# Bias and router loads on ScalarE's queue, six expert chunks ahead of the routing, and another order of the last sums

### Which function is being tuned?

```python
def memory_cross_attention(h, m, w_q, w_kv, w_o):
    ...
    p = jax.nn.softmax(scores, axis=-1).astype(v.dtype)
    o = jnp.einsum('bhsm,bmhd->bshd', p, v).reshape(b, s, d)
    return o @ w_o

def moe_ffn(h, w_router, b_router, w1, b1, w2, b2):     # h: 512 x 1024
    logits = (hf @ w_router + b_router).astype(jnp.float32)
    top_val, top_idx = lax.top_k(logits, TOP_K)          # 4 of 32
    gates = jax.nn.softmax(top_val, axis=-1)
    ...
    def expert_block(args):
        e, tok, g = args
        gu = hf[tok] @ w1[e] + b1[e]                     # 1024 x 2048
        gate = jnp.minimum(gu[:, :D_FF], SWIGLU_LIMIT)
        up = jnp.clip(gu[:, D_FF:], -SWIGLU_LIMIT, SWIGLU_LIMIT)
        act = (up + 1.0) * gate * jax.nn.sigmoid(SWIGLU_ALPHA * gate)
        return (act @ w2[e] + b2[e]) * g[:, None]        # 1024 x 1024
    ...

# the end of the second block
x = x + memory_cross_attention(...)
x = x + moe_ffn(rmsnorm_2(x, g_ffn[l]), ...)
return rmsnorm_2(x, g_final)
```

### Which lines change?

- The loads of the bias rows, the router's weights and the router's bias go on ScalarE's queue, after its early part of the last pass, and wait for other work than before; the bias rows lie elsewhere. The order within them is reversed.
- GpSimd's split works in place on 32-row parts where it worked on all 96 rows through a spare buffer: the third and fourth operations become two copies of 32 rows and a subtraction of 32 rows.
- Units 2 and 3 of the last projection get buffers of their own (7 and 8). Six chunks of the first expert, not three, are issued ahead of the barrier, at other points of SyncE's program, and the slots are used in another order.
- The logits of the first three tiles are computed before the last tile's rows are transposed; after the barrier only the last tile's are left.
- The first expert's row list is written before the experts' positions are worked out.
- At the end VectorE adds eleven gathered pairs and TensorE five; four pairs, not five, stand ahead of the last expert's second elementwise step. TensorE's sums of tiles 0 and 1 are added ahead of the last but one expert's rows, those of tiles 2 and 3 after them.

```diff
-        o = 11552
-        bexp = X[0:3 * NE, o:o + 3 * D]
-        o += 3 * D
-        bh = region(o, 3 * D // 2).bitcast(BF16)[0:3 * NE, :]
-        o += 3 * D // 2
+        bexp = X[0:3 * NE, 0:3 * D]
...
-        po = steps("pool", ["hi", "r1", "mid", "r2", "lo", "midc"])
-
-        def router_loads(sp):
-            sp.wait_ge(*when("pe", ("pool", LAST, 3)))
-            sp.dma_start(wr[:, :, :], t["w_router_2"][0].rearrange("(k p) e -> p k e", p=P)).then_inc(late_in, 16)
-            sp.dma_start(br[:, :], t["b_router_2"][0:1, :].to_broadcast([P, NE])).then_inc(late_in, 16)
+        po = steps("pool", ["hi", "r1", "mid1", "mid2", "r2", "lo"])
+
+        def router_loads(eng):
+            eng.wait_ge(*when("pe", ("ssum", LAST)))
+            eng.wait_ge(*when("pool", ("less", LAST, 3)))
             for i in range(3):
-                sp.dma_start(bexp[i * NE:(i + 1) * NE, :], t["b_expert"][:, :]).then_inc(late_in, 16)
+                eng.dma_start(bexp[i * NE:(i + 1) * NE, :], t["b_expert"][:, :]).then_inc(late_in, 16)
+            eng.dma_start(wr[:, :, :], t["w_router_2"][0].rearrange("(k p) e -> p k e", p=P)).then_inc(late_in, 16)
+            eng.dma_start(br[:, :], t["b_router_2"][0:1, :].to_broadcast([P, NE])).then_inc(late_in, 16)
...
+            second, third = slice(NE, 2 * NE), slice(2 * NE, 3 * NE)
             B = bexp
             eng.wait_ge(late_in, r_at)
             eng.tensor_copy(b3[:, :], B).then_inc(pool_done, 1)
             eng.wait_ge(pool_done, po["hi"])
             eng.tensor_tensor(B, B, b3[:, :], ALU.subtract).then_inc(pool_done, 1)
             eng.wait_ge(pool_done, po["r1"])
-            eng.tensor_copy(bh, B).then_inc(pool_done, 1)
-            eng.wait_ge(pool_done, po["mid"])
-            eng.tensor_tensor(B, B, bh, ALU.subtract).then_inc(pool_done, 1)
+            eng.tensor_copy(b3[second, :], B[second, :]).then_inc(pool_done, 1)
+            eng.tensor_copy(b3[third, :], B[third, :]).then_inc(pool_done, 1)
+            eng.wait_ge(pool_done, po["mid2"])
+            eng.tensor_tensor(B[third, :], B[third, :], b3[third, :], ALU.subtract).then_inc(pool_done, 1)
             eng.wait_ge(pool_done, po["r2"])
-            eng.tensor_copy(b3[2 * NE:3 * NE, :], B[2 * NE:3 * NE, :]).then_inc(pool_done, 1)
-            eng.tensor_copy(b3[NE:2 * NE, :], bh[NE:2 * NE, :]).then_inc(pool_done, 1)
+            eng.tensor_copy(b3[third, :], B[third, :]).then_inc(pool_done, 1)
...
-                    wring[2][:, 0:MU], wring[2][:, MU:2 * MU], region(12288, MU)]
+                    wring[2][:, 0:MU], wring[2][:, MU:2 * MU], region(12288, MU), region(2 * D, MU), words[:, 0:MU]]
...
-        buf_of = [(0, 1, 6)[j % 3] if j < THIRD else j % 2 if j < DURING else (0, 1, 2, 3, 4, 5)[(j - DURING) % 6] for j in range(len(unit_order) - 4)] + [3, 2, 3, 2]
+        buf_of = [(0, 1, 6)[j % 3] if j < THIRD else j % 2 if j < DURING else (0, 1, 2, 3, 4, 5)[(j - DURING) % 6] for j in range(len(unit_order) - 4)] + [3, 2, 7, 8]
...
+        AHEAD_W = 6
+        SLOTS = (1, 8, 7, 0, 2, 3, 4, 6, 5)
...
-        pel += unit_labels("mo", [s], range(2, 4)) + turned_labels("n4", s)
+        pel += unit_labels("mo", [s], range(2, 4)) + [("logits", s)] + turned_labels("n4", s)
...
+            def first_chunk(sp, i):
+                sp.dma_start(arena[:, SLOTS[i] * CHUNK:(SLOTS[i] + 1) * CHUNK], t["expert_w"][i, :, :]).then_inc(w_loaded[SLOTS[i]], 16)
...
-                else:
+                elif unit_at[unit][0] < 7:
                     sp.wait_ge(row_added, NT * GK)
...
                 if unit == ("mq", LAST, 3):
                     sp.wait_ge(*when("pe", ("ssum", LAST)))
+                    sp.wait_ge(*when("dve", ("sn", LAST, 3)))
+                    first_chunk(sp, 0)
+                if unit == ("mo", LAST, 1):
                     sp.wait_ge(*when("pool", ("less", LAST, 3)))
-                    router_loads(sp)
-                if unit == ("mo", LAST, 1):
+                    first_chunk(sp, 1)
+                    sp.wait_ge(*when("pe", ("sc", LAST, 1)))
+                    sp.wait_ge(rows_filled, 16 * fills)
+                    first_chunk(sp, 2)
+                    sp.wait_ge(pool_done, po["lo"])
+                if unit == ("mo", LAST, 2):
                     sp.wait_ge(*when("pe", ("mo", 1, 3)))
-                    for i in range(AHEAD_W):
-                        sp.dma_start(wring[i], t["expert_w"][i, :, :]).then_inc(w_loaded[i], 16)
+            for i in range(3, 5):
+                first_chunk(sp, i)
+            sp.wait_ge(*when("pe", ("mo", LAST, 1)))
+            first_chunk(sp, 5)
             for s in range(PASSES):
                 store_rows(s)
-            sp.wait_ge(rows_filled, 16 * fills)
             sp.wait_ge(moe_rows_out, 64)
...
+        def router_logits(tiles):
+            for k in range(KD):
+                for tt in tiles:
+                    mm = nc.tensor.matmul(bank[tt * NE:(tt + 1) * NE, placed_in["logits", LAST], 0:P], wr[:, k, :], aT[:, k, tt * P:(tt + 1) * P],
+                                          start=k == 0, stop=k == KD - 1, skip_group_check=True)
+            return mm
...
+            eng.wait_ge(late_in, r_at)
+            for s2 in TOGETHER:
+                eng.wait_ge(*when("dve", ("n4o", s2, len(TILES[s2]) - 1, 1)))
+            begin(eng, ("logits", s))
+            router_logits(range(TILES[s][0])).then_inc(mid_pe, did("pe", ("logits", s)))
             yield from mid_turn(eng, "n4", s, row_part(rows2[s]))
...
             yield from early_act(eng, s)
+            router_loads(eng)
             yield from mid_square(eng, "n3", s, rows_of_h(s), each_row(rows2[s], s), [[when("dve", ("o2", s, 3))]], 1)
...
             for kind in ("pt", "ov"):
                 yield from copies_act(eng, kind, s)
+            eng.wait_ge(pool_done, po["lo"])
             for s2 in range(PASSES):
                 yield from mid_square(eng, "n4", s2, rows_of_h(s2), each_row(rows2[s2], s2), [[when("dve", ("mo", s2, 3))], []], 1)
...
-        ON_PE = 3
-        summed = range(ON_PE * EK, NPAIR)
+        ON_DVE = 11
+        summed = range(ON_DVE, NPAIR)
...
-        BEFORE_CLIP, BEFORE_ACT = 2, 5
-        end_dv = steps("dve", [("add", tt, k) for tt in range(ON_PE) for k in range(EK)] + [("prev", tt) for tt in range(NT)]
-                       + [x for a in range(0, NT, 2) for x in [("last", a), ("last", a + 1), ("rstd", a), ("scale", a), ("rstd", a + 1), ("scale", a + 1)]])
+        BEFORE_CLIP, BEFORE_ACT = 2, 4
+        end_dv = steps("dve", [("add", i // EK, i % EK) for i in range(ON_DVE)] + [("last", tt) for tt in range(2)] + [("prev", tt) for tt in range(NT)]
+                       + [x for tt in range(2) for x in (("rstd", tt), ("scale", tt))] + [("last", tt) for tt in range(2, NT)]
+                       + [x for tt in range(2, NT) for x in (("rstd", tt), ("scale", tt))])
+        FULL = [("prev", 0), ("prev", 1), ("last", 2), ("last", 3)]
...
-                    if i == 5:
-                        sp.wait_ge(pool_done, po["midc"])
-                    if i == 7:
-                        sp.wait_ge(rows_in, 16)
...
-                    for c in (range(AHEAD_W, 6) if s == 0 else (0, 1, 3, 4, 5) if s == 1 else range(6)):
+                    for c in (() if s == 0 else (0, 1, 3, 4, 5) if s == 1 else range(6)):
...
-                eng.wait_ge(late_in, r_at)
-                for k in range(KD):
-                    for tt in range(NT):
-                        mm = nc.tensor.matmul(bank[tt * NE:(tt + 1) * NE, 0, 0:P], wr[:, k, :], aT[:, k, tt * P:(tt + 1) * P],
-                                              start=k == 0, stop=k == KD - 1, skip_group_check=True)
-                mm.then_inc(pe_done, 1)
+                router_logits(TILES[LAST]).then_inc(pe_done, 1)
...
-                gathered(ON_PE, range(2))
                 eng.wait_ge(act_done, ac["lasthot_T"])
                 eng.wait_ge(y_out[0], n + (FINAL + 1))
                 eng.sem_inc(pe_turn, 1)
-                of_last(0, True)
-                of_last(1, True)
-                gathered(ON_PE, range(2, EK))
+                for tt in range(2):
+                    of_last(tt, True)
                 eng.wait_ge(y_out[1], seconds[FINAL])
-                of_last(2, True)
-                of_last(ON_PE, False)
+                for tt in range(2, NT):
+                    gathered(range(max(tt * EK, ON_DVE), (tt + 1) * EK))
+                    of_last(tt, False)
...
                 for tt in range(NT):
-                    eng.wait_ge(dve_done, end_dv["last", tt])
+                    eng.wait_ge(dve_done, end_dv[FULL[tt]])
                     nc.scalar.activation(result[tt], h[:, tt, :], ACT.Square, accum_out=stat[:, tt:tt + 1])\
...
                 cnt = bank[:, 2, 0:NE]
                 V(nc.vector.scalar_tensor_tensor(out=key, in0=cnt, scalar=float(NE), in1=const("rev"), op0=ALU.mult, op1=ALU.add))
                 V(nc.vector.tensor_copy(cntf, cnt))
```

(57 more changed lines are left out.)

### Where does the old version spend its time?

The page is one execution under the profiler, slowest core; times in us unless marked ns, Lnnn a source line. Parts: engine busy times, 40 slices in busy tenths (PEclk is TensorE's granted clock), DMA queues, the critical chain, the costliest instruction groups (busy, mean ns, idle before and its releaser), DMA issues. The chain is left out here.

```text
span 2947.2 us, 35212 instructions
## 1 busy us (share of the span) xinstructions
PE 2392.0 (81%) x13267; PEld 1134.8 (39%) x13267; DVE 1397.8 (47%) x3100; ACT 867.6 (29%) x2618; POOL 720.9 (24%) x659
## 2 busy tenths in 40 slices
PE   8998897675435695566678999699999999999997
PEld 4444442242001362124335787433333333333332
DVE  3967777767778766654655433531111111111114
ACT  1143334544455546532632341101000100001101
POOL 0313444333434345532643011100000000000002
PEclk9999998786656898587878999799999999999998
DMA  4349999999999999999999767899999999999997
GB/s 180 107 152 379 406 406 399 420 415 419 418 421 397 408 414 397 413 417 413 413 420 412 283 243 213 320 387 409 421 411 404 420 412 406 412 421 410 412 414 286
DMA packets 150508, 1098.49 MB, mean 373 GB/s; under 512 B 19049, under 2 KB 26473, under 8 KB 50912
## 3 DMA queue, kind: packets, MB, share of 16 engines
q0 software_dynamic: 79808, 553.52, 46.1%
q1 hardware_dynamic: 62112, 531.15, 45.0%
q10 hardware_dynamic: 8416, 11.54, 1.1%
HBM read 1069.70 MB, written 31.33 MB: 374 GB/s over the span
## 5 line engine op out<-in xcount | busy, mean ns | idle before, releaser
L2432 PE MATMUL banks<-arena,spare 128*32 128x512 f32 (+1 forms) x2048 | 478.1, 776 | 427.9 <-ACT spare L2294 420.1
L2065 POOL DMA_INDIRECT arena<-in_expert_uv,picked x512 | 573.7, 1120 | 875.2 <-PE banks L2432 625.4
L2200 DVE SCALAR_TENSOR_TENSOR arena<-arena 128x1024 f32<-128x1024 f32 x384 | 472.1, 1232 | 343.5 <-DMA arena<-in_expert_uv,picked 338.8
L2834 PE MATMUL banks<-arena,aT 128*64 128x512 f32 (+1 forms) x4032 | 613.1, 504 | 19.8 <-DMA arena<-in_expert_w 19.2
L2834 PEld LDWEIGHTS banks<-arena,aT 128*64 128x64 f32 (+1 forms) x4032 | 212.1, 125 | 395.0 <-issue 351.4
L2432 PEld LDWEIGHTS banks<-arena,spare 128*32 128x32 f32 (+1 forms) x2048 | 83.6, 131 | 718.4 <-ACT spare L2294 587.9
L3075 DVE TENSOR_SCALAR aT<-banks 128x512 f32<-128x512 f32 (+1 forms) x49 | 30.0, 614 | 592.3 <-PE banks L2852 592.3
L2846 PE MATMUL banks<-arena,aT 128*64 128x512 f32 (+1 forms) x2016 | 305.5, 503 | 0.5 <-DMA arena<-in_expert_w 0.4
L2734 POOL DMA_INDIRECT picked<-moe_rows,extra x32 | 31.0, 969 | 963.2 <-PE banks L2820 901.5
L2279 ACT ACTIVATE spare<-spare 128x2 f32<-128x2 f32 x256 | 51.9, 203 | 650.8 <-DVE arena L2200 643.9
L2200 DVE SCALAR_TENSOR_TENSOR arena<-arena,extra 128x1024 f32<-128x1024 f32 x128 | 156.5, 1224 | 86.1 <-DMA arena<-in_expert_uv,picked 83.2
(11 more groups left out here) (380 smaller groups left out, 2711.9 us busy)
## 6 DMA issues: line engine op xcount, KB each, us to landing
arena<-in_expert_w SPq DMA_DIRECT2D x192, 2048.0 KB, 34.8
arena<-in_mid_w SPq DMA_DIRECT2D x71, 1024.0 KB, 7.2
expert_rows<-aT ACTq DMA_DIRECT2D x66, 128.0 KB
arena<-in_w_q SPq DMA_DIRECT2D x4, 2048.0 KB, 11.2
arena<-in_expert_uv,picked POOLq DMA_INDIRECT x512, 7.7
expert_rows<-arena SPq DMA_DIRECT2D x8, 1024.0 KB, 14.8
arena<-in_w_in SPq DMA_DIRECT2D x3, 2048.0 KB, 13.7
arena<-in_w_out SPq DMA_DIRECT2D x2, 2048.0 KB, 7.7
```

The lines of the kernel that those rows point to most:

```text
L2065: eng.indirect_dma_start(places[place_of[n]], None, uv_rows, bass.IndirectOffsetOnAxis(ap=eidx[:, n:n + 1], axis=0))\
L2200: nc.vector.scalar_tensor_tensor(out=u, in0=u, scalar=1.0, in1=token_rows(tt)[:, g, :], op0=ALU.mult, op1=ALU.mult, accum_out=dots[:, k:k ...
L2432: mm = nc.tensor.matmul(bank[lo:lo + width, sum_bank[tt] + half, :], diag[:, (n + g) % NDIAG, 0:width], places[place_of[n + g]][:, D + hal ...
L2834: mm = nc.tensor.matmul(bank[tile, b_, 0:width], xT[:, c % 2 * 4 + k, r0:r0 + nrows], w[:, k * D + lo:k * D + lo + width], start=c % 2 == ...
```

### How fast was the old version?

| | us |
|---|---|
| median of 3 (lowest to highest) | 2956.45 (2953.02 to 2956.62) |
| the profiled execution, its span | 2949.05, 2947.2 |
| TensorE busy, share of the span | 2392.0 (81%) |
| VectorE busy, share | 1397.8 (47%) |
| GpSimd busy, share | 720.9 (24%) |
| loads of expert chunks, each 2048.0 KB, count | 192 |
| their median from issue to landing | 34.8 |
| loads of three chunks issued, from | 1841.37 |
| barrier passed, first logits matmul | 1878.64 |
| first matmul of the first expert | 1899.99 |
| last matmul of the last expert's second product ends | 2926.14 |
| VectorE starts on the last but one expert's rows | 2928.18 |
| last scaling of a tile on VectorE ends | 2944.15 |

### What did the forecast say?

The prediction took DMA as the limit among the experts. Savings of 5.3, about 1 and 2.7 us made 9 us for the experts' numbers; with 1.2 us at the end the sum was 10 us, giving 2946.3 us, range 2940 to 2952.

### Faster or slower?

Run time went down by 0.51%.

The changed kernel takes 2937.61 us (median of 6, 2932.42 to 2944.5). The kernel before, run on the same chips, takes 2952.28 us (median of 6, 2946.44 to 2956.62). The ratio is 0.9949, with a 95% interval of 0.9935 to 0.9962; on 2952.28 us that is 15.1 us less, between 11.2 and 19.2 (the two medians differ by 14.7). The forecast was a gain of 10.1 us, to 2946.3 us.

The account below looks back on a forecast made before the run.

Parts of the forecast that it names:

- The stall ahead of the transposes: Ahead of the barrier, TensorE waits 5.33 us for a VectorE product beside GpSimd's 96-row subtraction; removing this saves 5.3 us.
- the waits for the last two units: Ahead of the barrier, own buffers for the last units remove a wait of 0.55 us and one like it, about 1 us.
- Loads on ScalarE's queue should land earlier: Ahead of the barrier, earlier loads mean the split is over before VectorE's product: 5.3 us saved.
- The logits: Three quarters of the 3.64 us of logits move into an idle stretch ahead of the barrier: 2.7 us.
- the first expert alone, I count none of it: First row list moves to just behind the counts, some 2 us earlier, serving only the first expert; none counted.
- the time of the experts' numbers: End of the routing, on which the stream of all other chunks hangs: 9 us earlier, carried through to the end.
- DMA's share of 1.01: Among the experts DMA is the limit: share 1.01 over 800 us, at 412 GB/s, beside 769 us of TensorE.
- The six chunks: Three additional early chunks, about 15 us of loading, remove little by themselves, as they ran before while DMA was otherwise idle.
- The end: One add fewer before the last elementwise step, and two sums filling the wait for the last but one expert's rows: 1.2 us.

### Why the forecast fell short of the gain

The main cause of the measured outcome is that the bias and router loads left SyncE's queue for ScalarE's: the bias split is over before VectorE makes the shares, and SyncE can load the last projection's units 2 and 3 early, into buffers of their own. Together this brings the barrier 8.4 us forward, of the 13.8 us that the trace has in all. The changed kernel takes 0.9949 of before. With the bias and router loads put back on SyncE's queue and all else as changed it takes 1.0001 [0.9991, 1.0011]; with these loads on ScalarE's queue as the only part of the change (the split in place goes with it) 1.0005 [0.9995, 1.0015]. So the queue is needed and does not do it alone. The first of these kernels does not lose by the old stall, though: 6.3 us go to a unit's load behind the small loads and a chunk, and 5.7 to SyncE's wait for the late split. That the units' loads are the other part is read from the trace of the second of these kernels; no run has just the two parts. The prediction had the direction and the first stall right, but the time fell below its range of 2940 to 2952 us. The level of before accounts for part of that: it was 2956.45 us when the prediction was made and 2952.28 beside the changed kernel. The other part is the gain, 15.1 us (11.2 to 19.2) and not 10.1.

**The stall ahead of the transposes: right, and its price too.** The prediction had 5.3 us. In the trace the transposes start 5.5 us earlier, counted from the start of the score products. VectorE's product of two SBUF operands took 6.47 us beside GpSimd's 96-row subtraction, and two of them take 1.29 us without it. The price was right because TensorE had other products until 5.33 us before the transposes; VectorE itself is done with the shares 12.1 us earlier. The Trainium skill, "SBUF — State Buffer", section "Who interferes with whom", says that a VectorE instruction with two SBUF inputs contends with a GpSimd instruction that reads SBUF, and that the later of the two waits for the whole of the other; by that rule the product, issued 0.40 us behind the subtraction, ends with it, and the trace agrees (it ends at 1846.61 us, the subtraction at 1846.06).

**Missed ahead of the barrier: what TensorE's clock gives back.** The transposes and value products behind the stall ran in a window with a granted clock of 0.75 and now run at 1.00; with the gap between them, from the first transpose to the projection's first product they take 5.7 us and not 7.0. From there to the barrier it is 1.7 us shorter, with the waits for the last two units gone (0.47 and 0.55 us before), for which the prediction had 1. So the barrier comes 8.4 us earlier, where the prediction's terms made 6.3.

**Why the queue helps was half seen.** "Loads on ScalarE's queue should land earlier" held: GpSimd's first cast moved from 0.8 us behind the start of the score products to 20.9 us ahead of it. But the last small load takes 11.6 us to land and took 10.4; it is only issued earlier (the bias rows do land faster, in 6.3 us and not 8.8). The Trainium skill, "DMA: Bandwidth & Descriptors", section "Issuing engines are not separate DMA queues", says that transfers of all issuing engines run on the same 16 DMA engines and interleave, so that another issuer saves issue time alone. Here what it saved was the place behind other loads and their waits in SyncE's program: the first of the five loads goes out 19.7 us earlier and the bias rows, now first among them, 25.1 us, where the issue of one of them takes 0.5 to 4.6 us. By the measurement, then, the saving is not the issue time alone.

**Not seen: the parts need each other.** With the queue alone the 5.5 us were won and spent again ahead of the barrier, in a wait of 5.34 us for unit 2's load behind three chunks, and in a clock of 0.50 after it. With the buffers but the late split, SyncE's wait for the split held back two units, three chunks and the row stores behind them, and TensorE stood 7.64 us at the barrier. The prediction priced the buffers at 1 us, the two waits that the trace showed; by these two traces their work is to let the rest of the gain through. Whether the buffers or the order of the loads around them does it is open.

**The logits: the term was wrong.** Three quarters of the products were moved out, and the prediction took three quarters of 3.64 us, 2.7. The 16 that were left take 3.45 us, so 0.2 was won. All 64 before and these 16 ran at a granted clock of 0.50, with 57 ns for a product when four tiles took turns and 216 ns when one was left; the 48 ahead of the barrier, three tiles in turn, took 1.95 us at 1.00. So the time follows the eight steps of the sum more than the number of products. The likely reason, which was not isolated, is that each product accumulates on the one just before it, in the same 32 columns, where four independent sums used to overlap.

**The step that failed: "the first expert alone, I count none of it".** The prediction held that the stream of chunks is the limit among the experts, so that only the time of the experts' numbers matters, and it left out some 2 us of an earlier row list. It put the numbers 9 us earlier. They come 8.3 us earlier from the start of the score products (68.3 us behind it before, 60.0 after), near the forecast only because 2.1 us more ahead of the barrier and 2.5 less at the logits nearly cancel: that was luck. Yet the first expert's matmul comes 11.7 us earlier, the gathers of the second to the sixteenth expert 11.1, and at the last expert's first bias products 11.1 are left. The runs show that both starts count. With the chunk stream 14.2 us late and the first expert on time, 14.6 us were lost at the end; with the first expert 12.8 us late and the numbers on time, 12.1 were lost, and both times were that of before. The link is the slots: with the first expert late, DMA stood idle for 7.5 us behind two chunks until that expert gave a slot back. DMA's share of 1.01 in the long stretch was read correctly, but it says who is the limit there, not what lets it start. From the barrier to the first expert the trace has 3.2 us less: 0.2 of logits, 2.1 of the row list (the first expert came 1.9 us later when it was put back), and 0.9 of a gather that lands in 4.3 us and not 5.2. How much of the list's 2 us alone reaches the end is open, as equal programs differ by more than that among the experts.

**The six chunks: right.** They were expected to remove little by themselves. With three ahead the time is 2937.47 us, ratio 0.9956 [0.9942, 0.997].

**The end: right in kind, too small.** The prediction had 1.2 us, and from the last expert's first bias products on the trace has 2.7. The moved add is worth 0.9. The rest of the new end, the order of the sums with one pair fewer on VectorE, is worth 3.3 when it is undone: with the old order VectorE waits 2.43 us for the last but one expert's rows, and the two sums fill that wait. Added up the two would be more than 2.7. The old end is not steady, though: with exactly the end of before, three kernels took 37.4, 37.9 and 38.9 us for it, and the changed end 35.2 us in five traces and 35.9 in a sixth. So the new end gives 2.2 to 3.7 us by these traces, and what the add alone wins under the old order (38.5 us) cannot be told.

In the trace the terms are then 8.4 to the barrier, 3.2 to the first expert, -0.5 among the experts and 2.7 at the end, 13.8 us, and the prediction's 6.3, 2.7, 0 and 1.2. The largest of the differences is the 3.0 us that the first expert gained behind the logits and that the prediction put at nothing.

### What carries over to other kernels?

A load that is late because its issuer is busy is not made early by more bandwidth: look at what stands in front of it in the issuer's program. When a stall is taken away, look for the next thing that its time was hiding, here a weight load behind larger ones; the gain may come only with both. Where DMA is the limit in steady state and its buffers come free by the consumer's work, the consumer's first piece of work sets the stream's start as much as the moment at which the first load is known.

### What did the runs show of the hardware?

- A gather of the first expert's rows landed in 4.3 us beside an idle DMA, and beside chunk loads of 2,048 KB in 5.2 us (the kernel before), 7.0 (three chunks ahead of the barrier) and 11.0 (the gather issued late): other loads can more than double it, but not every time.
- Products of 32 columns that add to one sum, one after the other, took 216 ns each at a granted clock of 0.50, and 57 ns each, at the same clock, where four sums took turns.
- VectorE's operation on 128x2 elements took 5.15 us beside GpSimd's 96-row subtraction and 0.17 us without it.
- TensorE's granted clock fell to 0.50 behind a wait of 5.34 us, and the 32 products behind it took 9.52 us in place of 7.07. Behind a wait of 1.95 us the last expert's 32 products kept 7.09 us.
